# A chunked recurrence solved by a doubled inverse, and memory queries multiplied in three passes

**Profile.** One profiled execution on the slowest core, in us unless ns is written; L12 is line 12 of the kernel. 1 busy time (PEld: TensorE's weight loads), 2 busy tenths in 40 slices (PEclk: granted clock), 3 DMA queues, 4 the chain that ended last, 5 costly groups with the idle time before them and its releaser, 6 DMA issues. The chain is left out here.

```text
span 1749.0 us, 25727 instructions
## 1 busy us (share of the span) xinstructions
PE 1575.6 (90%) x10205; PEld 1209.0 (69%) x10206; DVE 932.3 (53%) x1431; ACT 549.4 (31%) x808; POOL 264.0 (15%) x209
## 2 busy tenths in 40 slices
PE   3999997989998899879799999997389999999987
PEld 3898776556665899768656765785277777777753
DVE  7099993434563455464311220453666558555847
ACT  4120141432343111121101220211256457455743
POOL 4344421000000000002281000021000000000021
PEclk9999999999999999889899999998589999999999
DMA  6211101200000200032256110122386669666985
GB/s 244 76 61 48 43 30 70 74 1 1 1 1 11 88 3 3 2 114 92 107 172 231 72 48 0 62 95 81 141 314 248 245 256 386 251 254 249 386 320 192
DMA packets 40384, 221.88 MB, mean 127 GB/s; under 512 B 6641, under 2 KB 9585, under 8 KB 31601
## 3 DMA queue, kind: packets, MB, share of 16 engines
q1 hardware_dynamic: 23600, 161.16, 24.3%
q0 software_dynamic: 9648, 33.75, 5.6%
q10 hardware_dynamic: 7056, 25.83, 3.7%
HBM read 182.97 MB, written 37.75 MB: 126 GB/s over the span
## 5 line engine op out<-in xcount | busy, mean ns | idle before, releaser
L2211 PE MATMUL ps<-ex_w_hi,ex_x_hi 128*128 128x512 f32 x352 | 140.5, 399 | 4.1 <-DVE ex_x_lo L2155 4.1
L2211 PE MATMUL ps<-ex_w_lo,ex_x_hi 128*128 128x512 f32 x352 | 140.1, 398 | 0.0
L2211 PE MATMUL ps<-ex_w_hi,ex_x_lo 128*128 128x512 f32 x352 | 140.1, 398 | 0.0
L73 POOL TENSOR_TENSOR o_y<-o_z,o_gb 128x1024 f32<-128x1024 f32 x16 | 48.3, 3021 | 542.2 <-DVE o_z L67 542.2
L464 PE MATMUL ps<-x_hi,w_hi 128*128 128x512 f32 x288 | 116.4, 404 | 0.0
L464 PE MATMUL ps<-x_lo,w_hi 128*128 128x512 f32 x288 | 114.6, 398 | 0.0
L464 PE MATMUL ps<-x_hi,w_lo 128*128 128x512 f32 x288 | 114.6, 398 | 0.0
L1795 PE MATMUL ps<-actT,xa_wq 128*128 128x512 f32 x256 | 110.5, 592 | 0.0
L300 DVE SCALAR_TENSOR_TENSOR head<-actT,conv_w,head 128x1024 f32<-128x1024 f32 x60 | 102.5, 1748 | 1.1
L1795 PEld LDWEIGHTS ps<-actT,xa_wq 128*128 128x128 f32 x256 | 48.6, 190 | 59.5 <-issue 59.3
L1733 DVE COPY xa_qT<-ps 128x1024 f32<-128x1024 f32 x4 | 4.9, 1224 | 155.4 <-PE ps L1795 155.4
(11 more groups left out here) (440 smaller groups left out, 3586.3 us busy)
## 6 DMA issues: line engine op xcount, KB each, us to landing
w_gate<-in_moe_wg SPq DMA_DIRECT2D x16, 2048.0 KB, 8.9
w_up<-in_moe_wu SPq DMA_DIRECT2D x16, 2048.0 KB, 10.8
w_down<-in_moe_wd SPq DMA_DIRECT2D x16, 2048.0 KB, 12.2
y_dram<-ex_y ACTq DMA_DIRECT2D x23, 512.0 KB, 10.9
w_raw<-in_w_t SPq DMA_DIRECT2D x22, 512.0 KB, 3.5
y_dram<-xa_zero_row POOLq DMA_DIRECT2D x17, 512.0 KB, 16.0
o_res<-x_dram SPq DMA_DIRECT2D x16, 512.0 KB, 3.3
x_dram<-o_y ACTq DMA_DIRECT2D x16, 512.0 KB, 3.0
```

The lines of the kernel that those rows point to most:

```text
L73: nc.gpsimd.tensor_tensor(y, z, bias, ALU.add).then_inc(done, 1)
L2211: mm = nc.tensor.matmul(ps[:, bank, :], left[:, k, :], right, start=k == z == 0, stop=k == KT - 1 and z == 2)
```

**Timings so far.**

| what | us |
|---|---|
| median of 3 runs (lowest to highest) | 1748.08 (1747.04 to 1748.83) |
| the profiled execution, its own time | 1750.77 |
| its span in the trace | 1749.0 |
| TensorE busy in the span | 1575.6 (90%) |
| recurrence, first to last product of `Y` | 574.8 to 720.8 |
| memory stage, first key product to the end of the last head | 868.0 to 1106.9 |

**Task.**

```python
def wkv7_scan(r, decay, k, v, a_vec, b_vec):
    ...
    def step(state, inp):
        r_t, w_t, k_t, v_t, a_t, b_t = inp
        sa = jnp.einsum('bhvk,bhk->bhv', state, a_t)
        state = (state * w_t[:, :, None, :] + sa[..., None] * b_t[:, :, None, :]
                 + v_t[..., None] * k_t[:, :, None, :])
        return state, jnp.einsum('bhvk,bhk->bhv', state, r_t)
    ...
def mem_cross_attention(x, mem, wq, wk, wv, wo):
    B_, S_, _ = x.shape
    M_ = mem.shape[1]
    q = (x @ wq).reshape(B_, S_, N_MEM_HEADS, MEM_HEAD_DIM)
    k = (mem @ wk).reshape(B_, M_, N_MEM_HEADS, MEM_HEAD_DIM)
    v = (mem @ wv).reshape(B_, M_, N_MEM_HEADS, MEM_HEAD_DIM)
    s = jnp.einsum('bshd,bmhd->bhsm', q, k).astype(jnp.float32) * (MEM_HEAD_DIM ** -0.5)
    p = jax.nn.softmax(s, axis=-1).astype(v.dtype)
    o = jnp.einsum('bhsm,bmhd->bshd', p, v).reshape(B_, S_, D_MODEL)
    return o @ wo
```

**Patch.** In the recurrence, a matrix `W`, starting as I plus the transpose of X, takes the place of the two-sided `Y`. Five times the product of a power of X with `W` (64 columns) is added to it. At the end it is applied once to each side: the natural copy `A_nat` and the values' product `AV`, two sets of eight products into one bank, which ScalarE copies to `G` in one go. X is kept in two buffers as its transpose was, and the order of the two squarings is swapped.

In the memory stage, x and each head's query weights are split into a rounded part and a rest, and each query product becomes three. ScalarE rounds x and VectorE makes its rest, into the space that the split output weights take later; GpSimd splits the query weights head by head. The output weights are loaded once x is split, over x itself, and are split during the last head: ScalarE rounds all eight tiles, VectorE and GpSimd make the rest of four each.

```diff
+        X, XT, W, AN, AV = (sb(n, [P, 2, 2, 2, C]) for n in ("X", "XT", "W", "A_nat", "AV"))
...
+        G = sb("G", [P, 8, C])
+        g1T, V2 = (G[:, 4 * n:4 * n + 4, :].rearrange("p (x q) c -> p x q c", x=2) for n in range(2))
...
-        Y = sb("Y", [P, 2, 2, 2, P])
...
-                    tt(U[:, :, :], state_ps(0), Y[:, r, x, :, C:P], ALU.add).then_inc(u_kept, 1)
+                    tt(U[:, :, :], state_ps(0), V2[:, x], ALU.add).then_inc(u_kept, 1)
...
+                        if j < LEVELS - 2:
+                            dve.wait_ge(sqTd, n * (LEVELS - 2) + j + 1)
+                            nc.vector.tensor_copy(flat(XT[:, (j + 1) % 2]), psv(1, C)).then_inc(sqT_kept, 1)
+                        if j:
+                            dve.wait_ge(wprod, n * (LEVELS - 1) + j)
+                            w = flat(W[:, r])
+                            tt(w, w, psv(6, C), ALU.add).then_inc(wadd, 1)
...
-                        nc.vector.tensor_copy(flat(Y[:, r])[:, :, C:P], psv(3, C)).then_inc(ak_kept, 1)
+                        nc.vector.tensor_copy(flat(AV[:, r]), psv(3, C)).then_inc(ak_kept, 1)
+                        dve.wait_ge(masked, 3 * n + 1)
+                        tt(flat(W[:, r]), flat(XT[:, 0]), msk(i2[:, :]), ALU.add).then_inc(wadd, 1)
...
-                        nc.scalar.copy(flat(g1T), psv(5, C)).then_inc(g1T_kept, 1)
+                        act.wait_ge(g1_made, n)
+                        nc.scalar.copy(G[:, :, :].rearrange("p n c -> p (n c)"), ps[:, 5, :]).then_inc(g1T_kept, 1)
...
+                    for j in range(LEVELS - 1):
+                        act.wait_ge(sqd, n * (LEVELS - 1) + j + 1)
+                        nc.scalar.copy(flat(X[:, (j + 1) % 2]), psv(0, C)).then_inc(sq_kept, 1)
...
                         if j < LEVELS - 1:
                             for x, q, h in every:
-                                last = mm(psv(1, C)[h, 2 * x + q], X[h, x, q, :], XT[h, j % 2, x, q, :])
-                            last.then_inc(sqTd, 1)
+                                last = mm(psv(0, C)[h, 2 * x + q], XT[h, j % 2, x, q, :], X[h, j % 2, x, q, :])
+                            last.then_inc(sqd, 1)
                         if j < LEVELS - 2:
                             for x, q, h in every:
-                                last = mm(psv(0, C)[h, 2 * x + q], XT[h, j % 2, x, q, :], X[h, x, q, :])
-                            last.then_inc(sqd, 1)
+                                last = mm(psv(1, C)[h, 2 * x + q], X[h, j % 2, x, q, :], XT[h, j % 2, x, q, :])
+                            last.then_inc(sqTd, 1)
                         if j:
-                            pe.wait_ge(yadd, n * LEVELS + j)
-                        for x, q, h in every:
-                            last = mm(psv(6, P)[h, 2 * x + q], XT[h, j % 2, x, q, :], Y[h, r, x, q, :])
-                        last.then_inc(yprod, 1)
+                            pe.wait_ge(wadd, n * LEVELS + j)
+                            for x, q, h in every:
+                                last = mm(psv(6, C)[h, 2 * x + q], X[h, j % 2, x, q, :], W[h, r, x, q, :])
+                            last.then_inc(wprod, 1)
...
-                            last = mm(psv(5, C)[h, 2 * x + q], Y[h, 1 - r, x, q, 0:C], i2[h, :])
-                        last.then_inc(g1_turned, 1)
+                            mm(psv(5, C, 4 * C)[h, 2 * x + q], W[h, 1 - r, x, q, :], AV[h, 1 - r, x, q, :])
+                        for x, q, h in every:
+                            last = mm(psv(5, C)[h, 2 * x + q], AN[h, 1 - r, x, q, :], W[h, 1 - r, x, q, :])
+                        last.then_inc(g1_made, 1)
...
+        x_hi, x_lo = wo_hi, wo_lo = wo_parts
+        wo_raw = actT
...
+            load_q(0)
+            load_v(0)
...
+            sp.wait_ge(x_split, KT)
+            sp.dma_start(wo_raw[:, :, :], A["xa_wo"]).then_inc(wo_in, 16)
...
+                sp.wait_ge(wq_split, 2 * h)
+                load_q(h)
...
+            def split_q(h):
+                pool.wait_ge(wq_in, 16 * h + 16)
+                for c in range(2):
+                    if h:
+                        pool.wait_ge(q_done, 2 * h)
+                    nc.gpsimd.tensor_copy(wq_hi[:, c], wq[:, c]).then_inc(wq_rounded, 1)
+                    pool.wait_ge(wq_rounded, 2 * h + c + 1)
+                    nc.gpsimd.tensor_tensor(wq_lo[:, c], wq[:, c], wq_hi[:, c].bitcast(F32), ALU.subtract).then_inc(wq_split, 1)
...
+            for h in range(1, NH):
+                split_q(h)
+            for k in range(1, KT, 2):
+                pool.wait_ge(wo_rounded, k + 1)
+                nc.gpsimd.tensor_tensor(wo_lo[:, k, :], wo_raw[:, k, :], wo_hi[:, k, :].bitcast(F32), ALU.subtract)
...
+            for k in range(KT):
+                nc.scalar.copy(x_hi[:, k, :], actT[:, k, :]).then_inc(x_rounded, 1)
...
                     if t + 2 < TT:
                         exps(t + 2)
+                    if last:
+                        if t == 0:
+                            act.wait_ge(wo_in, 16)
+                            act.wait_ge(q_done, 2 * NH)
+                        nc.scalar.copy(wo_hi[:, t, :], wo_raw[:, t, :]).then_inc(wo_rounded, 1)
...
+            for k in range(KT):
+                dve.wait_ge(x_rounded, k + 1)
+                nc.vector.tensor_tensor(x_lo[:, k, :], actT[:, k, :], x_hi[:, k, :].bitcast(F32), ALU.subtract).then_inc(x_split, 1)
...
+                    if last and t % 2:
+                        k = t - 1
+                        dve.wait_ge(wo_rounded, k + 1)
+                        nc.vector.tensor_tensor(wo_lo[:, k, :], wo_raw[:, k, :], wo_hi[:, k, :].bitcast(F32), ALU.subtract)
...
                 for c in range(2):
+                    pe.wait_ge(wq_split, 2 * h + (c + 1))
                     for n in range(2):
                         for k in range(KT):
-                            mm = nc.tensor.matmul(ps[:, 2 * c + n, :], wq[:, c, k, :], actT[:, k, n * HALF:(n + 1) * HALF],
-                                                  start=k == 0, stop=k == KT - 1)
+                            if c == n == 0:
+                                pe.wait_ge(x_split, k + 1)
+                            for z, (left, right) in enumerate(((wq_hi, x_hi), (wq_hi, x_lo), (wq_lo, x_hi))):
+                                mm = nc.tensor.matmul(ps[:, 2 * c + n, :], left[:, c, k, :], right[:, k, n * HALF:(n + 1) * HALF],
+                                                      start=k == z == 0, stop=k == KT - 1 and z == 2)
```

More of the change, by code:

```diff
@@ L1348, in stage_rwkv @@
         spare = rk.kk[:, 0, :]
-        X, XT = sb("X", [P, 2, 2, C]), sb("XT", [P, 2, 2, 2, C])
+        X, XT, W, AN, AV = (sb(n, [P, 2, 2, 2, C]) for n in ("X", "XT", "W", "A_nat", "AV"))
         akT = spare[:, 0:4 * C].rearrange("p (x q c) -> p x q c", x=2, q=2)
-        g1T = spare[:, 4 * C:8 * C].rearrange("p (x q c) -> p x q c", x=2, q=2)
+        G = sb("G", [P, 8, C])
+        g1T, V2 = (G[:, 4 * n:4 * n + 4, :].rearrange("p (x q) c -> p x q c", x=2) for n in range(2))
         rT = rk.kk[:, :, 8 * C:16 * C].rearrange("p r (n x q c) -> p r n x q c", n=2, x=2, q=2)
@@ L1354, in stage_rwkv @@
         vc = rk.kk[:, 1, 0:8 * C].rearrange("p (r x q c) -> p r x q c", r=2, x=2, q=2)
-        Y = sb("Y", [P, 2, 2, 2, P])
         U, S, S_sum = (sb(n, [P, 2, C]) for n in ("U", "S", "S_sum"))
         low, upp, upi = rk.low[:, :], rk.upp[:, :], rk.cm[:, 2, 0, :]
-        names = "scored masked nat nat_kept ak ak_kept yprod yadd sqTd sqd sq_kept sqT_kept g1_turned g1T_kept u u_kept m o s_kept".split()
-        scored, masked, natd, nat_kept, akd, ak_kept, yprod, yadd, sqTd, sqd, sq_kept, sqT_kept, g1_turned, g1T_kept, u_d, u_kept, m_d, o_d, s_kept = (s(n) for n in names)
+        names = "scored masked nat nat_kept ak ak_kept wprod wadd sqTd sqd sq_kept sqT_kept g1_made g1T_kept u u_kept m o s_kept".split()
+        scored, masked, natd, nat_kept, akd, ak_kept, wprod, wadd, sqTd, sqd, sq_kept, sqT_kept, g1_made, g1T_kept, u_d, u_kept, m_d, o_d, s_kept = (s(n) for n in names)
         loop_chain = s("loop_chain")
@@ L1410, in level @@
                     def level(j):
[L1411 to L1417, removed]
+                        if not fresh:
+                            return
+                        if j < LEVELS - 2:
[5 more added lines that the diff above has]
+                            tt(w, w, psv(6, C), ALU.add).then_inc(wadd, 1)
                     if fresh:
                         dve.wait_ge(scored, n + 1)
-                        tt(flat(X[:, :, :, :]), psv(0, C), msk(low), ALU.mult)
+                        tt(flat(X[:, 0]), psv(0, C), msk(low), ALU.mult)
                         p1, p2 = (psv(b, P).rearrange("p n (h c) -> p n h c", h=2) for b in (1, 2))
@@ L1457, in pair @@
                     if old:
-                        act.wait_ge(g1_turned, n)
-                        nc.scalar.copy(flat(g1T), psv(5, C)).then_inc(g1T_kept, 1)
+                        act.wait_ge(g1_made, n)
```

(79 more changed lines are left out.)

**After the run.** Run time went down by 1.8%.

The kernel takes 1715.66 us (median of 4 runs, 1714.81 to 1717.28) for 1748.45 us before: a ratio of 0.9818, 95% interval 0.9802 to 0.9834. The profiled execution has a span of 1715.5 us for 1749.0.

The account below looks back on a forecast made before the run. TensorE was taken to set the pace in both stages (busy 105.11 of 113 us in the recurrence, 27 of 27 in the query products). Sum: 1748 - 15 (memory stage) - 16 (recurrence) = 1717 us, range 1706 to 1729.

Parts of the forecast that it names:

- 16 us less in the recurrence: Recurrence: about 2.1 us saved a pair of chunks, over 8 pairs, 16 us.
- 15 us less in the memory stage: Memory stage: some 21 us saved on query products, less costs at its start and in the last head; net 15 us.
- each pair of chunks gets about 2.1 us shorter: Recurrence: 2.2 us a pair if TensorE alone ruled; with level 1 gaining nothing and level 4 more, about 2.1 us.
- the product taken out: Recurrence, level 0: each pair loses one product of 128 columns, put at 0.82 us.
- the price of the second set behind the scores: Recurrence: each pair gains one set of 16 records for the answers' second part, costing 0.47 us.
- level 1 can't be shorter than about 1.77 us: Recurrence, level 1: second squaring, its copy and hand-over take at least 1.77 us, so level 1 (1.75 us) gains nothing.
- level 4 gains twice what its narrower product saves: Recurrence, level 4: the awaited addition falls from 0.69 to 0.42 us and the product is shorter: 0.7 us instead of 0.36.
- the granted clock only as a danger for the new kernel: Recurrence: TensorE's clock falling for half of 145 us adds some 60 us, about 1777 us; thought unlikely, any slower time 0.04.
- three passes save 0.16 us a product: Memory stage queries: a float32 product takes 0.86 us, three passes 0.70; over 128 products some 21 us.
- the start of the memory stage costs up to 1 us: Memory stage, first head: GpSimd's split of the first query weights, 1.05 + 2.35 us after landing, may cost up to 1 us.
- the output weights' split costs 5 us in the last head: Memory stage, last head: ScalarE gets 8 x 1.05 us in a 1.95 us step; 4 us there, 1 us at its end.

**Why the prediction was right, and which of its steps were off.**

The prediction was 1717 us (1706 to 1729), the sum of 16 us less in the recurrence and 15 us less in the memory stage; measured 1715.66 us. The main cause of the gain is TensorE's shorter work in two stages that it paces: in the traces of the two kernels the recurrence gives 20.8 us, and the memory stage 14.0 with 0.7 us more in the stage behind it. The 14.0 us is on the high side: by the other runs with the new memory stage it is 12.2 to 12.9. With the new recurrence alone the kernel took 1728.63 us, with the new memory stage alone 1737.58 us, for 1745.89 us with neither on that chip. These two gains add up to 25.6 us, less than the whole change's; the two stages' lengths in the same runs add up to 32.6.

- That each pair of chunks gets about 2.1 us shorter: right in its mechanism, slightly too small. The period fell from 19.16 to 16.86 us, by 2.30. The part with level 0 and the outputs gained 0.99 us where the product taken out had been put at 0.82; the price of the second set behind the scores came out as put (0.48 us for 0.47). The total was then rounded down to 16 where eight pairs of 2.1 are 16.8; eight pairs in fact gave 17.9 us (13.7 over six periods, 1.9 in the first, 2.3 in the last).
- That level 1 can't be shorter than about 1.77 us, as the copy of its second squaring ends it: right in kind. It went from 1.81 to 1.72 us; the result of that squaring is there 0.21 us after its products are issued and not 0.27.
- That level 4 gains twice what its narrower product saves, as the addition it waits for gets shorter: held, 0.64 us. The 0.7 us put for it was rounded up, for its two terms, 0.36 and 0.27, make 0.63, and the 1.10 us of wait behind it was the weight loads'; the products waited 0.88 us before and 0.61 after. With an extra set of 0.46 us put into level 4, the period stayed at 16.86 us; the same set in level 0 made it 17.32 us. A forecast by TensorE's busy time alone would have charged both alike.
- Missed: the end of the recurrence. I argued about the granted clock only as a danger for the new kernel, where it might fall for half of the recurrence; it kept 1.00 there. It was the old one that lost it: its clock fell from 1.00 to 0.50 while the last chunks were carried, and the four products behind (eight records) took 5.74 us. With the new recurrence, in all six kernels that have it, they take 3.67 us. Behind the last pair's own products, the carrying of the last chunks got 1.4 us shorter and the stretch from those four products to the next stage 1.2 us, since the clock falls in the new kernel too, a little later. That is 2.6 of the 2.9 us (20.8 less 17.9) that the sum lacked; the rest was there before the first pair. How much of the 1.4 us is the clock's wasn't separated.
- That three passes save 0.16 us a product: held. A head's 32 products took 27.5 us before and 22.0 after, 0.17 each, in the later heads of all six traces. From one head to the next the time fell from 59.46 to 53.77 us, by 5.7.
- That the start of the memory stage costs up to 1 us: too small. The first head gained 3.4 us where the later ones gained 5.7, so the start costs 2.3 us in the changed kernel's trace. In the five other runs with the new memory stage the first head took 59.4 to 59.5 us for 57.7, so there it costs 3 to 4 us, by the first head of the kernel before in two traces (61.2 and 61.9 us). The queries start 1.1 us sooner in them, but TensorE waits 1.3 us more for VectorE's last rest of x, and 1.5 to 1.6 us for a scaling of the probabilities that ran beside GpSimd's next split. The size of GpSimd's work was off: I took 1.05 + 2.35 us from when it ran beside TensorE alone, and here, beside VectorE's rests of x, its first rounding and rest took 1.83 and 3.20 us, and the second rounding 2.03.
- That the output weights' split costs 5 us in the last head because ScalarE's eight roundings overfill its step: the size nearly held (the last head and its end are 6.4 us longer than before), but by luck. ScalarE's 2.08 us of work in a step of 1.95 us gives 0.13 us a step and 1 us in eight; nothing stood behind the other 3 us, and the cause named was the smaller part. With GpSimd's four rests left out and ScalarE's roundings kept, the stretch from the last head's first score to the next stage was 3.6 us shorter, with all of the split left out 6.5 us. GpSimd's rests cost in two ways: VectorE's scaling of the probabilities, 0.35 us by itself, took 1.6 to 2.1 us three times as it stood until GpSimd was done, and TensorE's gap to the next stage was 4.70 us for 3.29.

The Trainium skill has the rule for the last two points, the start of the memory stage and the last head, in SBUF — State Buffer, "Who interferes with whom": VectorE and GpSimd share one pair of SBUF ports, held for a whole instruction, so that a `tensor_scalar` on VectorE in a mode that uses both ports stands behind whatever GpSimd started, and an addition or subtraction with both inputs in SBUF does against a GpSimd instruction that reads SBUF. The traces agree: in the last head a 0.35 us scaling that begins during a 2.38 us rest ends 0.15 us after it, and with GpSimd's rests left out all eight keep 0.35 us. That the scaling runs in such a mode no row shows.

The misses in the recurrence made the gain larger, those in the memory stage smaller, so the sum came out within 2 us with terms that were 4.8 and 1.7 us off (16 for 20.8, 15 for 14.0 less 0.7). That it came so close is in part luck: the main mechanism held in both stages, less work for TensorE where it sets the pace, but the sizes of both terms didn't.

**What to carry to other kernels.**

Before taking products out of a dependent chain, find for each link whether the engine or the hand-over ends it: here a set of products costs 0.46 us in one level and nothing in another, and the gain is the sum over links, not the busy time removed. When work moves from an idle moment to a busy one, price it by what it holds up as well as by its own length: four GpSimd instructions of 2.4 to 3.2 us cost 3.6 us through another engine's 0.35 us instructions and through the barrier. One trace can flatter a stage: the first head of the memory stage took 57.7 us in the changed kernel's trace and 59.4 or more in five others. Compare stage starts in both traces: two halves of a sum can be off in opposite directions and the total looks exact.

**What the runs showed of the hardware.**

- The end of a serial stage can carry a clock loss into the next stage: the same four products (eight records) took 3.67 us at a granted clock of 1.00, and 5.74 us when it had fallen to 0.50 some 6 us earlier and was back at 1.00 only for the last of them.
- Three-pass products were equally dense in all executions: 22.0 us for the 96 of a later head, 0.229 us each, in all six traces, with the granted clock reading 1.00 where it was read.
- Small shifts decide how far GpSimd holds up VectorE: in the one trace where GpSimd's first split began 0.6 us later, VectorE's eighth rest took 2.06 us and not 3.4, no scaling of the first head was held up, and that head was 1.7 us shorter. That the shift is the cause wasn't tried.
- A stage whose last work was GpSimd's ended later than one whose last work was ScalarE's: 1.7 us from that work's end to the next stage's first transfer, for 0.5 us.
- With VectorE and GpSimd subtracting side by side from SBUF both lose: GpSimd's rest took 3.2 us for 2.35, and one of VectorE's took 3.36 us for 1.22.
